# Stick-breaking heads: the value products of two heads in turns of one block instead of one head after the other

## The chip, the cores and the metric

The kernel is one program on the 8 NeuronCores of a Trainium2 chip. Every core computes 64 of the 512 tokens of the output and recomputes for itself what it needs of the tokens before; the cores exchange nothing. The time is device microseconds of the slowest core. Each core has TensorE (PE, with its weight loads listed as PEld), VectorE (DVE), ScalarE (ACT), GpSimd (POOL) and SyncE (SP, which here starts nearly all DMAs). Each engine runs its own instruction queue in order, and they wait for each other through semaphores.

## What is computed

Two layers, float32. Layer 0: RMSNorm, one input projection that feeds four gated-linear-attention heads and eight stick-breaking heads, one output projection, residual, then RMSNorm and a gated convolutional FFN. Layer 1: RMSNorm, sliding-window attention, residual, the same FFN; then a last RMSNorm. The part that matters here:

```python
def stick_breaking(q, k, v):
    """A[t,s] = sigmoid(z_ts) * prod_{s<j<t} (1 - sigmoid(z_tj)), z = q.k/sqrt(D)."""
    ...
        w = jnp.where(mask, jnp.exp(log_beta + suffix), 0.0)
        return jnp.einsum('bhqk,bkhd->bqhd', w.astype(v.dtype), v)
```

The change is in that last product, weights (queries by keys) times values (keys by 64 columns), for 8 heads.

## The kernel before

A core keeps 194 queries of layer 0 (its 64, and 130 before them that layer 1 and the convolutions need) and 512 keys in four blocks of 128. Activations lie with channels on partitions and tokens along the free dimension.

Weights come from HBM in units of 128 x 1024 float32. SP loads a unit into `w_raw` (L557), ScalarE rounds it into `w_hi` (step `hi`, L643), VectorE takes the difference into `w_lo` (step `lo`, L952), and TensorE multiplies high and low parts (L1294 to L1296; in the output projection and the FFN L1301 and L1303). A unit's buffer is given back through `unit_done`.

The order of everything in layer 0's mixer is written out by hand in the list `SEQ0`. Each engine walks the whole list and emits only the steps that are its own, so the list sets the queue order on each engine: for instance `... hi14 pv0 lo14 u11:5-8 cp2 turn3 ae11 hi15 u12:0-3 oh0 lo15 cp3 ol0 pv1 u12:3-8 ...`. The steps around the change, for a head i or a pair i of heads:

- `z`, `sig`, `left`: scores on TensorE (L1377, L1378), sigmoids on ScalarE (L702, L703), running product and weights on VectorE (L1020, L1024).
- `turn`: TensorE transposes the weights of head i into PSUM banks 6 and 7 (L1385, L1388).
- `cp`: ScalarE copies them to `sbW[i % 2]` (L709, L710), with 66 + 128 query columns for each of the key blocks 0 to 2, and 128 for block 3 (its 66 earlier queries see no key there).
- `pv`: TensorE multiplies with the values, for pair i the heads 2i and 2i + 1 (L1397 for the 66 earlier queries, L1401 for the 128 later ones). The stationary operand is a block of values, 128 keys by 64 columns; the moving operand is the block's weights. The result of head 2i goes to partitions 0 to 63 of PSUM, that of head 2i + 1 to partitions 64 to 127; the 66 columns are the last of bank 6, the 128 columns the first of bank 7. It waits for both copies, for the values, and through `weights_banks` for the earlier uses of the two banks.
- `oh`, `ol`: ScalarE (L715) and VectorE (L1028) take the pair's result into the high and low parts of `oc`, the operand of the output projection.
- `go`, `goc`, `gsq`, `gn`, `gln`: linear-attention heads: product on TensorE (L1454), copy (L731), square on VectorE (L1056), sum over the head on TensorE (L1459), logarithm on ScalarE (L735).

The list has pv0 and pv1 among the projections, pv2 behind `go1` and before `gn1`, and pv3 as TensorE's last step of attention. Behind it comes the output projection `out0`: for each of its first two units TensorE does the five blocks that are ready early and then the three late ones (`late`, the last pair of heads and two linear-attention heads), whose operands are VectorE's `gol1` and `ol3`. `mixer_done` holds SP's further loads and ScalarE's further splits, into buffers that overlay the mixer's, until the last pv.

Of the kernel before, what the change touches and what calls it, by code (L numbers as in the profile page):

```python
# [29 lines left out]
P = 128  # L30
# [3 lines left out]
TT = T // P  # L34
# [5 lines left out]
SH, SD = 8, 64  # L40
# [10 lines left out]
WIN0 = WIN1 + HALO  # L51
# [81 lines left out]
QA = WIN0 - P  # L133

W_OFF = (0, WIN0, 2 * WIN0, 3 * WIN0)
# [57 lines left out]
def trunk(nc, xT, w_mix0, w_mix1, w_up, w_up1, w_down0, small, wg2, bias, w_down1, gain_row, out):  # L193
    ctx = ExitStack()
    with ctx:
# [35 lines left out]
        vb, va = xv[:, 0:TT, :], xv[:, TT:KC, :]  # L231
# [3 lines left out]
        sbW = [s0(f"sbW{k}", [P, WN]) for k in range(2)]  # L235
# [70 lines left out]
        flat = ps[:, :, :].rearrange("p b t -> p (b t)")  # L306
# [7 lines left out]
        O_AT = (B_W + 1) * T - QA  # L314
# [974 lines left out]
        def _(pe):  # L1289
            mm = nc.tensor.matmul  # L1290
# [73 lines left out]
            for step in SEQ0:  # L1364
# [4 lines left out]
                name, i = step_of(step)  # L1369
                if name == "ssq":  # L1370
                    sum_squares(0)
                elif name == "z":
                    j, rows = i // 2, slice(SD * (i % 2), SD * (i % 2) + SD)
# [5 lines left out]
                elif name == "turn":  # L1379
                    pe.wait_ge(sb_weight, i + 1)  # L1380
                    weights_banks(pe, step)
                    for k in range(TT):
                        at = W_AT[k // 2] + W_OFF[k] - W_OFF[k // 2 * 2]
# [4 lines left out]
                        ins = nc.tensor.transpose(flat[:, at:at + P], sbG[i % 2][:, k * P:(k + 1) * P], ident[:, :])  # L1388
                    ins.then_inc(sb_turned, 1)
                elif name == "pv":  # L1390
                    pe.wait_ge(sb_w, 2 * i + 2)
                    pe.wait_ge(b_taken, b_before(MIX0.index(("vb", 3)) + 1))
                    weights_banks(pe, step)
                    for hh in range(2):
                        h, rows, w = 2 * i + hh, slice(SD * hh, SD * hh + SD), sbW[hh]
                        for k in range(TT - 1):
                            mm(flat[rows, O_AT:O_AT + QA], vb[:, k, h * SD:(h + 1) * SD], w[:, W_OFF[k]:W_OFF[k] + QA],  # L1397
                               start=k == 0, stop=k == TT - 2)
                        for k in range(TT):
                            at = W_OFF[k] + (QA if k < TT - 1 else 0)  # L1400
                            ins = mm(flat[rows, O_AT + QA:O_AT + WIN0], vb[:, k, h * SD:(h + 1) * SD], w[:, at:at + P],  # L1401
                                     start=k == 0, stop=k == TT - 1)
                    ins.then_inc(sb_pv, 1)
                elif name == "gt":
                    pe.wait_ge(consts, N_CONSTS)
                    pe.wait_ge(b_taken, b_before(MIX0.index(("kg", 2)) + 1))
                    for tt in range(TT):
                        ins = nc.tensor.transpose(ps[0:RANK, B_G, tt * P:(tt + 1) * P], kg[:, tt, GH * GK:KG], ident[:, :])
                    ins.then_inc(g_t, 1)
                elif name == "gz":  # L1410
                    pe.wait_ge(wg2_loaded, 16)
                    pe.wait_ge(g_tcopy, 1)
                    for tt in range(TT):
                        ins = mm(ps[:, B_G + tt // 2, (tt % 2) * 256:(tt % 2) * 256 + GH * GK],
                                 gaT[:, tt * P:(tt + 1) * P], wg2_sb[:, :], start=True, stop=True)
                    ins.then_inc(g_z, 1)
                elif name == "gs":
                    pe.wait_ge(g_log, 1)
                    for tt in range(TT):
                        ins = mm(ps[:, B_G + tt // 2, (tt % 2) * 256:(tt % 2) * 256 + GH * GK], tri16[:, :],  # L1420
                                 gL[:, tt * GH * GK:(tt + 1) * GH * GK], start=True, stop=True)
                    ins.then_inc(g_sum, 1)
                elif name == "gd":
                    pe.wait_ge(g_exp, 1)
                    for tt in range(TT):
                        for p in range(GH // 2):
                            col = p * NCH + 2 * tt
                            ins = mm(ps[:, B_G, col:col + 2], gL[:, tt * GH * GK + p * P:tt * GH * GK + (p + 1) * P],
                                     ind16[:, :], start=True, stop=True)
                    ins.then_inc(g_total, 1)  # L1430
                elif name == "gkv":
# [4 lines left out]
                    for h in (2 * i, 2 * i + 1):  # L1436
                        for c in range(NCH):
                            tok = slice(CHUNK * (c % 2), CHUNK * (c % 2) + CHUNK)
                            ins = mm(ps[GK * (h % 2):GK * (h % 2) + GK, B_G + c % 2, (c // 2) * GV:(c // 2 + 1) * GV],
                                     kg[tok, c // 2, h * GK:(h + 1) * GK], va[tok, c // 2, h * GV:(h + 1) * GV],  # L1440
                                     start=True, stop=True)
                    ins.then_inc(g_kv, 1)
                elif name == "go":
# [4 lines left out]
                    for h in (2 * i, 2 * i + 1):  # L1448
                        rows = slice(GK * (h % 2), GK * (h % 2) + GK)
                        for c in range(NCH - 4, NCH):  # L1450
# [3 lines left out]
                            ins = mm(ps[:, B_G + h % 2, toks], st[i][rows, c, :], qaT[rows, i, toks], start=True, stop=True)  # L1454
                    ins.then_inc(g_o, 1)
                elif name == "gn":
                    pe.wait_ge(g_osq, i + 1)
                    for a in range(2):
                        ins = mm(ps[:, B_G + a, 0:WIN0], ones[:, :], gq[i][:, a, :], start=True, stop=True)  # L1459
# [31 lines left out]
            for m in range(UP):  # L1491
# [5 lines left out]
                if u in WHOLE:  # L1497
                    pe.wait_ge(w_loaded[raw_slot(u)], 16 * loads_to(u))
                    for c in range(KC):
                        pe.wait_ge(xn_ready, c + 1)  # L1500
                        ins = mm(ps[:, m % 4, 0:WIN0], w_raw[raw_slot(u)][:, c * P:(c + 1) * P], xn[:, c, :], start=c == 0,
                                 stop=c == KC - 1)
# [81 lines left out]
            for step in SEQ1:  # L1584
                name, i = step_of(step)
# [216 lines left out]
```

## Time and profile before

| | |
|---|---|
| median of 3 runs | 517.88 us (516.84 to 518.12) |
| span of the profiled execution, core 1 | 512.8 us |
| spans of the 8 cores in it | 505.2 to 512.8 us |
| TensorE busy | 480.9 us, 94% |
| VectorE busy | 374.9 us, 73% |
| ScalarE busy | 347.2 us, 68% |
| DMA | 101.74 MB, mean 198 GB/s |
| pv records on TensorE (L1397, L1401) | 48 and 64 |

The span is one execution on its slowest core; the median of the runs is 5.1 us longer, as it holds what lies around the first and the last instruction. A float32 product appears as two weight loads and two matmul records. Shares of busy time are averages over stages with different bounds, so the rows below are read by place.

### The profile page before, as it was taken

The numbers are of one execution on the slowest core, as the hardware profiler recorded it, in microseconds if no ns is written. First come the engines' busy times: TensorE is split into PE (matmuls) and PEld (weight loads), VectorE is DVE, ScalarE is ACT, GpSimd is POOL, SyncE is SP. The second block draws the span as 40 slices with busy tenths as digits, with TensorE's granted clock in tenths as the row PEclk, the third lists the DMA queues.
The fourth block names the chain that finished last, engine by engine and source line by source line (L and its number), as shares of the span: only waits on it lengthen the run. The fifth ranks groups of instructions, "written<-read, shape, count | busy, mean of one in ns | idle before, by whom it ended". The sixth has DMA issues, their size and how long they took to land.

```text
span 512.8 us, 7765 instructions; the slowest of 8 cores (505.2 to 512.8 us)
## 1 busy us (share of the span) xinstructions
PE 480.9 (94%) x2847; PEld 398.0 (78%) x2847; DVE 374.9 (73%) x650; ACT 347.2 (68%) x572; POOL 17.0 (3%) x38
## 2 busy tenths in 40 slices
PE   6989999999989896999999999999996899999993
PEld 5975768888778796989999999999776555555662
DVE  4953462224562985899999998777796579988995
ACT  6766751514365861878888887556686599888975
POOL 3002030000010100000000000000000000000000
PEclk8896879999989999799999999999999899999997
DMA  7962022313220169699776555899996585999991
GB/s 208 336 232 83 1 84 82 120 46 116 91 82 1 43 208 315 200 305 333 236 226 189 165 165 146 256 272 319 305 337 198 151 243 167 309 336 338 338 319 36
DMA packets 31144, 101.74 MB, mean 198 GB/s; under 512 B 3505, under 2 KB 4674, under 8 KB 31106
## 3 DMA queue, kind: packets, MB, share of 16 engines
q1 hardware_dynamic: 30738, 100.37, 62.8%
q10 hardware_dynamic: 368, 0.87, 0.6%
q8 instruction: 23, 0.38, 0.3%
q14 instruction: 15, 0.12, 0.1%
HBM read 100.96 MB, written 0.26 MB: 197 GB/s over the span
## 4 chain that ended last, share of the span: by engine, by line
PE 66%; DVE 13%; DMA 7%; ACT 6%; SPq 3%; issue 3%; DVEq 0%; ACTq 0%
PE ps L1301 21%; PE ps L1303 10%; PE ps L1294 8%; PE ps L1295 8%; PE ps L1296 8%; DMA w_raw<-w_down 5%; DVE w_lo L952 5%; ACT w_hi L643 3%; PE ps L1532 2%; DMA w_raw<-w_mix 2%; DVE sbA L1020 2%; PE ps L1377 1%; PE ps L1401 1%; DVE rinv L968 1%; SPq L569 1%
## 5 line engine op out<-in xcount | busy, mean ns | idle before, releaser
L952 DVE TENSOR_TENSOR w_lo<-w_raw,w_hi 128x1024 fp32r<-128x1024 f32 (+2 forms) x183 | 208.3, 1159 | 68.9 <-ACT w_hi L643 68.4
L643 ACT ACTIVATE w_hi<-w_raw 128x1024 fp32r<-128x1024 f32 (+2 forms) x183 | 180.8, 1006 | 64.1 <-PE ps L1296 44.1
L1301 PE MATMUL ps<-h_parts,w_hi 128*128 128x388 f32 x336 | 98.6, 364 | 1.2 <-DVE us L1109 1.2
L1303 PE MATMUL ps<-h_parts,w_lo 128*128 128x194 f32 x336 | 85.3, 254 | 0.0
L1301 PEld LDWEIGHTS ps<-h_parts,w_hi 128*128 128x128 f32 x336 | 63.4, 189 | 1.5 <-DVE us L1109 1.4
L1303 PEld LDWEIGHTS ps<-h_parts,w_lo 128*128 128x128 f32 x336 | 64.3, 191 | 0.0
L1301 PE MATMUL ps<-y,w_hi 128*128 128x384 f32 x176 | 50.5, 361 | 0.0
L1303 PE MATMUL ps<-y,w_lo 128*128 128x192 f32 x176 | 44.0, 250 | 0.0
L1294 PE MATMUL ps<-h_hi,w_hi 128*128 128x194 f32 (+1 forms) x112 | 39.0, 349 | 3.0 <-DVE h_lo L991 2.4
L1294 PE MATMUL ps<-w_hi,h_parts 128*66 128x512 f32 (+1 forms) x102 | 41.8, 410 | 0.0
L1295 PE MATMUL ps<-w_lo,h_parts 128*66 128x512 f32 (+1 forms) x102 | 38.4, 376 | 0.0
L1296 PE MATMUL ps<-w_hi,h_parts 128*66 128x512 f32 (+1 forms) x102 | 38.2, 375 | 0.0
L1295 PE MATMUL ps<-h_lo,w_hi 128*128 128x194 f32 (+1 forms) x112 | 36.9, 329 | 0.0
L1296 PE MATMUL ps<-h_hi,w_lo 128*128 128x194 f32 (+1 forms) x112 | 36.7, 327 | 0.0
L1294 PE MATMUL ps<-w_hi,h_hi 128*128 128x512 f32 (+1 forms) x96 | 35.5, 370 | 0.0
L1295 PE MATMUL ps<-w_lo,h_hi 128*128 128x512 f32 (+1 forms) x96 | 34.6, 361 | 0.0
L1296 PE MATMUL ps<-w_hi,h_lo 128*128 128x512 f32 (+1 forms) x96 | 34.5, 360 | 0.0
L1303 PEld LDWEIGHTS ps<-y,w_lo 128*128 128x128 f32 x176 | 33.6, 191 | 0.0
L1301 PEld LDWEIGHTS ps<-y,w_hi 128*128 128x128 f32 x176 | 33.0, 188 | 0.0
L1120 DVE SCALAR_TENSOR_TENSOR cv<-us,par,cv 128x192 f32<-128x192 f32 x88 | 30.6, 402 | 0.0
L1294 PEld LDWEIGHTS ps<-h_hi,w_hi 128*128 128x128 f32 x112 | 22.8, 204 | 9.4 <-issue 4.1
L785 ACT ACTIVATE cv<-us,par 128x192 f32<-128x192 f32 x44 | 21.7, 542 | 6.3 <-DVE us L1109 6.3
(243 smaller groups left out, 828.1 us busy)
## 6 DMA issues: line engine op xcount, KB each, us to landing
w_raw<-w_up SPq DMA_DIRECT2D x88, 512.0 KB, 8.0
w_raw<-w_mix SPq DMA_DIRECT2D x52, 512.0 KB, 6.5
w_raw<-w_down SPq DMA_DIRECT2D x22, 512.0 KB, 9.7
w_raw<-w_down SPq DMA_DIRECT2D x16, 384.0 KB, 3.9
w_raw<-w_down SPq DMA_DIRECT2D x16, 320.0 KB, 3.8
xv<-xT SPq DMA_DIRECT2D x8, 256.0 KB, 7.5
x<-xT SPq DMA_DIRECT2D x1, 776.0 KB, 14.5
bias_sb<-bias ACTq DMA_DIRECT2D x1, 576.0 KB, 10.1
```

Of the source, the lines that this page charges most:

```text
L569: sp.dma_start(wg2_sb[:, :], wg2).then_inc(wg2_loaded, 16)
L643: s.activation(w_hi[split_slot(u)][:, 0:cols], w_raw[raw_slot(u)][:, 0:cols], ACT.Copy).then_inc(w_hi_ready, 1)
L785: s.activation(cv[i % 2][:, k, :], us[i % 2][:, k, HALO:WIN0], ACT.Identity, bias=tap(0, 2 * i + k, 3), scale=tap(0, 2 * i + k, 2)).then_i ...
L952: v.tensor_tensor(w_lo[split_slot(u)][:, 0:cols], w_raw[raw_slot(u)][:, 0:cols], w_hi[split_slot(u)][:, 0:cols].bitcast(F32), ALU.subtract ...
L1020: v.tensor_tensor_scan(A[:, 0:ZN][:, ::-1], A[:, 0:ZN][:, ::-1], sbR[:, :][:, ::-1], 1.0, ALU.mult, ALU.max).then_inc(sb_left, 1)
L1120: v.scalar_tensor_tensor(acc, us[i % 2][:, k, HALO - back:WIN0 - back], tap(0, 2 * i + k, 2 - back), acc, ALU.mult, ALU.add).then_inc(conv ...
L1294: mm(dst, w[0], m[0], start=first, stop=False, skip_group_check=shared)
L1295: mm(dst, w[0], m[1], start=False, stop=False, skip_group_check=shared)
L1296: return mm(dst, w[1], m[0], start=False, stop=last, skip_group_check=shared)
L1301: mm(ps[:, bank, 0:2 * n], w[0], hi_lo.rearrange("p a t -> p (a t)"), start=first, stop=False, skip_group_check=True)
L1303: return mm(ps[:, bank, 0:n], w[1], hi_lo[:, 0, :], start=False, stop=last, skip_group_check=True)
L1532: ins = mm(dst, h_whole[:, k, :], w_raw[raw_slot(u)][:, k * T:(k + 1) * T], start=False, stop=k == WHOLE_KC - 1)
```

## The change

In `pv`, the loop over the two heads was outside and the loops over the key blocks inside: all seven products of the first head, then all seven of the second. Now the heads are the inner loop: block 0 of the first head, block 0 of the second, block 1 of the first, and so on, first for the 66 columns, then for the 128. Operands, destinations, `start` and `stop` marks, waits and the one signal on the last product are the same.

```diff
-                    for hh in range(2):
-                        h, rows, w = 2 * i + hh, slice(SD * hh, SD * hh + SD), sbW[hh]
-                        for k in range(TT - 1):
-                            mm(flat[rows, O_AT:O_AT + QA], vb[:, k, h * SD:(h + 1) * SD], w[:, W_OFF[k]:W_OFF[k] + QA],
-                               start=k == 0, stop=k == TT - 2)
-                        for k in range(TT):
+                    def value_tile(hh, k):
+                        h = 2 * i + hh
+                        return slice(SD * hh, SD * hh + SD), sbW[hh], vb[:, k, h * SD:(h + 1) * SD]
+
+                    for k in range(TT - 1):
+                        for hh in range(2):
+                            rows, w, values = value_tile(hh, k)
+                            mm(flat[rows, O_AT:O_AT + QA], values, w[:, W_OFF[k]:W_OFF[k] + QA], start=k == 0, stop=k == TT - 2)
+                    for k in range(TT):
+                        for hh in range(2):
+                            rows, w, values = value_tile(hh, k)
                             at = W_OFF[k] + (QA if k < TT - 1 else 0)
-                            ins = mm(flat[rows, O_AT + QA:O_AT + WIN0], vb[:, k, h * SD:(h + 1) * SD], w[:, at:at + P],
-                                     start=k == 0, stop=k == TT - 1)
+                            ins = mm(flat[rows, O_AT + QA:O_AT + WIN0], values, w[:, at:at + P], start=k == 0, stop=k == TT - 1)
                     ins.then_inc(sb_pv, 1)
```

## Rows read from the trace of the kernel before

**Rows 1.** The page: the span, and the chain that ended last, by engine
```profile
span 512.8 us, 7765 instructions; the slowest of 8 cores (505.2 to 512.8 us)
...
PE 66%; DVE 13%; DMA 7%; ACT 6%; SPq 3%; issue 3%; DVEq 0%; ACTq 0%
```

**Rows 2.** Chain that ended last, 80 to 210 us, shares by line
```profile
by line: PE ps L1294 13.1%; PE ps L1295 12.5%; PE ps L1296 12.4%; PE ps L1301 9.8%; issue 6.3%; DVE sbA L1020 6.2%; PE ps L1401 4.9%; PE ps L1303 4.4%; DVE sbG L1024 2.6%; PE ps L1439 2.4%; PE ps L1397 2.0%; DVE st L1051 1.9%; DVE xn L1092 
```

**Rows 3.** The same chain around the fourth step: start us, us, what
```profile
178.29 0.44 ACT sbW L710
...
179.04 0.53 PE ps L1397 x6
...
181.30 0.37 PE ps L1301
```

**Rows 4.** Timeline of PE, first step: start us, us, engine, line, operation
```profile
93.61 0.56 PE L1397 MATMUL ps<-sbW,xv 128*64 128x66 f32 x6
94.01 0.71 PE L1401 MATMUL ps<-sbW,xv 128*64 128x128 f32 x5
94.45 0.27 PE L1397 MATMUL ps<-sbW,xv 128*64 128x66 f32 x1
...
94.85 1.04 PE L1401 MATMUL ps<-sbW,xv 128*64 128x128 f32 x8
```

**Rows 5.** Lines 1397 and 1401, core 1: min/median/max ns, first and last start
```profile
L1397 PE MATMUL ps<-sbW,xv x48: 220/222/272, 93.6 to 180.2; 128*64 128x66 f32 x48
...
L1401 PE MATMUL ps<-sbW,xv x64: 270/272/275, 94.0 to 181.0; 128*64 128x128 f32 x64
```

**Rows 6.** Line 1573 durations, then timeline rows of lines 1573 and 1439
```profile
L1573 PE MATMUL ps<-prT,v x16: 272/273/323, 394.5 to 395.9; 128*64 128x128 f32 x16
...
394.54 0.66 PE L1573 MATMUL ps<-prT,v 128*64 128x128 f32 x8
...
123.52 1.59 PE L1439 MATMUL ps<-xv,kg 64*64 64x128 f32 x32
```

**Rows 7.** Timeline of all engines before the second step
```profile
99.57 0.36 DVE L1028 TENSOR_TENSOR oc<-ps,oc 128x194 fp32r<-128x194 f32 x1
...
100.08 0.54 PE L1397 MATMUL ps<-sbW,xv 128*64 128x66 f32 x6
```

**Rows 8.** Timeline around the third step, then line 1459 by itself
```profile
157.88 0.56 DVE L1056 TENSOR_TENSOR gL<-kg 128x388 f32<-128x388 f32 x1 [3.99 <-ACT kg L731]
...
159.46 0.93 PE L1459 MATMUL ps<-gL,ones 128*128 128x194 f32 x4
...
L1459 PE MATMUL ps<-gE,ones x4: 529/532/685, 149.2 to 150.3; 128*128 128x194 f32 x4
L1459 PE MATMUL ps<-gL,ones x4: 325/328/432, 159.5 to 160.1; 128*128 128x194 f32 x4
...
  DVE gE L1056: 1.6, 1
```

**Rows 9.** Timeline behind the fourth step, TensorE and VectorE
```profile
182.81 0.35 DVE L1028 TENSOR_TENSOR oc<-ps,oc 128x194 fp32r<-128x194 f32 x1
...
184.19 0.36 PE L1301 MATMUL ps<-oc,w_hi 128*128 128x388 f32 x1
```

**Rows 10.** Busy by stretch, core 1: us, PE, PEld, DVE, ACT, POOL, clock, DMA, GB/s
```profile
212.00:300.00 88.00, 86.82 (x594) 86.52 (x592) 88.00 (x166) 74.72 (x132) 0.00 (x0) 1.00 0.78 234
...
440.00:500.00 60.00, 59.14 (x249) 35.10 (x247) 54.83 (x116) 50.66 (x89) 0.00 (x0) 1.00 1.00 331
```

**Rows 11.** Core 3: its span, and line 1397 on it
```profile
core 3: 507.9 us, clock 0.971
...
L1397 PE MATMUL ps<-sbW,xv x48: 220/222/272, 87.7 to 174.6; 128*64 128x66 f32 x48
```

**Rows 12.** Busy by stretch, 140 to 157 us, core 1 and then core 4
```profile
140.00:157.00 17.00, 14.88 (x94) 12.23 (x93) 9.61 (x9) 8.50 (x12) 1.76 (x2) 0.90 0.19 64
...
140.00:157.00 17.00, 14.87 (x116) 12.56 (x115) 8.03 (x11) 9.01 (x14) 1.37 (x2) 1.00 0.12 46
```

## The prediction

> **What bounds the kernel now.** I read four views in this order: the page for the whole, the chain of work that ended last around the stick-breaking value products, TensorE's own timeline inside such a product, and then what sits just behind each product on the other engines.
>
> The page [rows 1] gives a span of 512.8 us and, in the chain that ended last, TensorE 66%, VectorE 13% and DMA 7%. That alone doesn't say that a microsecond off TensorE is a microsecond off the end, so the places count. The changed step is `pv` (lines 1397 and 1401), which runs four times, once for each pair of heads. The chain goes through it: lines 1401 and 1397 hold 4.9% and 2.0% of the chain from 80 to 210 us, 9.0 us of 130 [rows 2], which is all four steps at 2.2 us. The chain of the fourth [rows 3] runs from ScalarE's copy of the weights (L710) into pv at 179.04 and out of it at 181.30 into the output projection (L1301). The reader is to see there that the step is entered as soon as its operand is there and left by TensorE itself.
>
> Inside a step [rows 4] is the point of the case. Each float32 product appears as two matmul records. One head's six records of L1397 (66 columns) begin at 93.61 and its eight of L1401 (128 columns) at 94.01. At 94.45, when five of these eight have started, the second head's L1397 records appear between the first head's: two tiles of 64 columns of the array are at work at once. That lasts 0.4 us. From 94.85 the second head's eight L1401 records run alone, x8 in 1.04 us. So in the present order the array works on both heads for only about a fifth of the 2.2 us.
>
> **The change, part by part.** The same products are issued in another order, in the step's old place: 14 a step, seven a head, which are 28 records a step (6 + 8 a head). Nothing is added, no wait, copy, DMA or semaphore is moved, and the one signal stays on the same last product (second head, last block). No other engine and no queue gets another instruction.
>
> Cost of one step now: spacing of the 128-column records is (1.04 - 0.27) / 7 = 0.11 us, with 0.27 us the duration of one [rows 4, 5]. First start to last start is 94.85 + 7 x 0.11 - 93.61 = 2.01 us.
>
> Cost of one step after, if the heads run side by side: a head alone needs 94.01 - 93.61 = 0.40 us for its L1397 records and 7 x 0.11 = 0.77 us to the start of its last L1401 record, 1.17 us; the second head starts behind the first by one short step, which I put at 0.01 us (below). 1.18 us against 2.01: 0.83 us less each, 3.3 us for four.
>
> Is side by side what it will be? The trace of before has the same shape elsewhere. The value products of layer 1 (L1573) [rows 6] write two heads into the two halves of one PSUM bank, 64 columns of the array each; eight records of 128 columns take 0.66 us, where one after the other would take 7 x 0.11 + 0.27 = 1.04. From first to last start that is 0.66 - 0.27 = 0.39 us. Four records on one half need 3 x 0.11 and 0.05 more for the first, which is the longest (323 instead of 273 ns): 0.38. So both halves run at the full rate and start 0.01 us apart, which is my 0.01 us above. Those heads change after four records, not after two. For a change every two records there is L1439 [rows 6], which alternates between two row halves: 32 records in 1.59 us, (1.59 - 0.27) / 31 = 0.043 us each where 0.11 is the rate of one tile. So neither sharing a bank nor handing over every two records costs anything visible where each is shown alone; that both together do not is the extrapolation. Bounds of the unknown: 1.18 us a step at best; at worst no overlap, 0.40 + 8 x 0.11 + 0.40 + 7 x 0.11 = 2.45 us, 0.44 more than now, because the 0.4 us of overlap that exists would go too. I take 1.18, as L1573 is the nearest row in every respect but the turn length.
>
> The rows of L1573 show two heads writing one bank at the full rate of both. The Trainium skill, TensorEngine Tiling, section Restrictions and Gotchas, says that different row tiles can't access the same PSUM bank at once. In this change, unlike today's overlap (66 columns in bank 6 beside 128 columns in bank 7), both heads are always in the same bank; if that rule reached to column tiles, the step would be the serial 2.45 us. By the trace it doesn't, and it stays as a rival.
>
> **Does 0.83 us reach the end, four times?** For each step I look at what is late next.
>
> First and second: here TensorE has little idle time, so whatever it saves moves its own later work. The second starts at 100.08, behind VectorE's L1028 (99.57 + 0.36 = 99.93) [rows 7], which stands in VectorE's queue behind the split of a weight unit (`lo15`), which needs ScalarE's `hi15`, which needs the weight buffer that TensorE gives back with `u11:5-8`, its first work after the first step. All of that moves with the first step, so its saving is whole.
>
> Third: behind it comes L1459 at 159.46, whose other operand is VectorE's L1056, 157.88 + 0.56 = 158.44 [rows 8]. New time 159.46 - 0.83 = 158.63: still later, by 0.19 us. ScalarE's L715 (the first copy of the result) waits for the step itself and moves with it. Whole.
>
> Fourth: TensorE goes into the output projection at 181.3 [rows 3], does ten block products and at 184.19 (2.89 us later, 0.29 us each) needs what VectorE finishes last, L1028 at 182.81 + 0.35 = 183.16 [rows 9], behind a VectorE queue that is busy without a break and doesn't move. New time 184.19 - 0.83 = 183.36: 0.2 us to spare. SP's loads of the last two units of the projection and of what follows wait for this step (lines 485 to 490) and come earlier with it. The cover is thin: if the step gained 0.3 us more, or VectorE were 0.3 us later, what lies over would be lost.
>
> Then the end. Between 212 and 300 us VectorE is busy 88.00 of 88.00 us, and between 440 and 500 the DMA share is 1.00 [rows 10]. Neither is a fixed date: both queues are released by what TensorE finished. The cores of this same run test it. Core 3 starts its last L1397 record 5.6 us ahead of core 1 (174.6 against 180.2) and ends 4.9 us ahead (507.9) [rows 5, 11]. Seven eighths of a lead arrive. The missing eighth of 3.3 us is 0.4; as the two cores also differ in their clock, I keep it in the range, not in the sum.
>
> Sum: 512.8 - 3.3 = 509.5 us for the profiled execution; the runs' median lies 5.1 us above its span (517.88), so 514.6 us.
>
> **Rivals.**
> 1. The serial case: two heads in one bank, or a handover every two records, close the overlap. Against it L1573 and L1439; for it, that no row has both. Place: inside the four steps. Price +0.44 us each, 1.8 us, 519.7 us. The deciding point: a step has 13 handovers, so from 0.83 / 13 = 64 ns for each the gain is gone, and above that it is slower.
> 2. Partly absorbed: the products shrink but the third or the fourth step meets its 0.2 us of cover, or an eighth to a fifth is lost in the DMA-bound end. It leaves 1.6 to 2.8 us, 515.1 to 516.3. For it: the two thin covers. Against: both are just enough by the rows.
> 3. The clock. Core 1's granted clock is 0.90 in 140 to 157 us, core 4's is 1.00 in the same window [rows 12]: at half clock TensorE's L1459 takes 532 ns (median) where it takes 328 otherwise [rows 8]. An average of 0.90 over 17 us is a stretch at the lower of the clock's two levels (1.2 instead of 2.4 GHz) that costs 0.10 x 17 = 1.7 us at most; before it TensorE had waited 1.6 us for VectorE. A shifted kernel may lose or catch such a stretch: 514.6 - 1.7 = 512.9 or 514.6 + 1.7 = 516.3. As core 1 already has one in this part, losing it is the likelier.
> 4. The order changes nothing, because the engine reorders by itself as much as it can: 517.9. Against it: today's second L1401 block runs with nothing beside it.
>
> **How the numbers follow.** Forecast, all of the saving: 0.55. Partly absorbed: 0.17. One low-clock stretch less 0.10, one more 0.06. Nothing: 0.07. Serial: 0.05. A difference of under 0.3% (1.6 us) can't be told from none here. Faster by more than that (under 516.3): 0.55 + 0.10, nearly all of the 0.17, a little of the 0.06: 0.82. Same: the rest of those and the 0.07: 0.13. Slower: 0.05. The range goes from 512.6 (a low stretch less) to 516.6 (absorbed down to 1.3 us): it leaves out the serial case and the case of nothing, 0.12, and a little at either end.
>
> **What would show it.** Right: L1397 and L1401 records of one step alternate from start to end, a step lasts 1.2 to 1.4 us from its first start to that of the next line instead of 2.2, the same TensorE durations of 222 and 272 ns, and the next step's distance shrinks by the same. L1459 after the third step starts about 0.8 us after VectorE's L1056 began. The output projection runs on after its tenth product with no idle time. Wrong inside the step: x8 blocks of L1401 alone, or spacing above 0.055 us for one record. Wrong behind it: an idle TensorE in front of the eleventh product or of L1459, named by VectorE; or a granted clock that differs between the two profiles after 93 us.

## The result, and the profile after

The changed kernel takes 513.47 us (median of 4 runs, 512.42 to 514.21) against 517.57 us (4 runs, 516.84 to 518.12): ratio 0.9924, interval 0.9902 to 0.9946, 4.1 us less. On another chip, 12 runs beside 23 of the kernel before, it came to 0.9960 (0.9931 to 0.9989). The two intervals share 0.9931 to 0.9946; the forecast's 3.3 us of 517.9 are 0.9936. In some executions, whatever the kernel, the cores of one half of the chip show a lower clock and take longer; the ratios and the medians over executions leave these out, and of the profiles only that of `e7_states_too` is of such an execution.

The page after, its span, slowest core's engines and the chain by engine:

```profile
span 511.4 us, 7765 instructions; the slowest of 8 cores (502.4 to 511.4 us)
...
PE 477.9 (93%) x2847; PEld 393.7 (77%) x2847; DVE 374.9 (73%) x650; ACT 347.4 (68%) x572; POOL 16.2 (3%) x38
...
PE 61%; DVE 16%; DMA 9%; ACT 6%; SPq 4%; issue 3%; ACTq 0%; DVEq 0%
```

VectorE and ScalarE do the same work in the same time (374.9 us as before, and 347.4 against 347.2), TensorE is busy 3.0 us less (480.9 to 477.9). (The slowest core is now core 4; lines 1397 and 1401 have become 1401 and 1406, and later lines moved by four: L1459 is L1463, L1573 is L1577.)

TensorE's timeline in the first step of the changed kernel, which answers to [rows 4]:

```profile
94.71 0.57 PE L1401 MATMUL ps<-sbW,xv 128*64 128x66 f32 x12
95.11 1.05 PE L1406 MATMUL ps<-sbW,xv 128*64 128x128 f32 x16
96.09 0.36 PE L1294 MATMUL ps<-h_hi,w_hi 128*128 128x194 f32 x1
```

The mixture of x5, x1, x2 rows has become two rows. Twelve 66-column records take 0.57 us, where six took 0.56; sixteen 128-column records take 1.05 us, where the second head's eight alone took 1.04. The second head costs 0.01 us. Duration of a record: 222 and 272 ns (medians of lines 1401 and 1406), as before.

The third step, timeline of all engines, answering to [rows 8]:

```profile
155.12 0.57 PE L1401 MATMUL ps<-sbW,xv 128*64 128x66 f32 x12
...
155.75 0.56 DVE L1056 TENSOR_TENSOR gL<-kg 128x388 f32<-128x388 f32 x1 [3.09 <-ACT kg L731]
...
156.50 0.93 PE L1463 MATMUL ps<-gL,ones 128*128 128x194 f32 x4
156.83 0.33 ACT L715 ACTIVATE oc<-ps 128x194 fp32r<-128x194 f32 x1 [1.11 <-PE ps L1406]
```

L1463 starts 0.75 us after L1056 began (before: 1.58), and L1056 ends at 156.31: 0.19 us of cover are left (the time by which VectorE is ahead of TensorE's need), the number of the forecast.

The fourth step and the projection behind it, answering to [rows 9]:

```profile
176.09 0.57 PE L1401 MATMUL ps<-sbW,xv 128*64 128x66 f32 x12 [0.80 <-ACT sbW L710]
176.46 1.08 PE L1406 MATMUL ps<-sbW,xv 128*64 128x128 f32 x16
177.47 0.44 PE L1301 MATMUL ps<-oc,w_hi 128*128 128x388 f32 x1
...
179.86 0.35 DVE L1028 TENSOR_TENSOR oc<-ps,oc 128x194 fp32r<-128x194 f32 x1
180.14 0.36 PE L1301 MATMUL ps<-oc,w_hi 128*128 128x388 f32 x1
180.43 0.36 PE L1301 MATMUL ps<-oc,w_hi 128*128 128x388 f32 x1
```

180.43 is the eleventh block product. VectorE's operand for it is there at 180.21 (179.86 + 0.35), and the distance from the tenth is 0.29 us as before: no idle time.

### Where the time went, stage by stage

The slowest core's total is a blunt measure here. In these profiles the cores reach the first value step anywhere between 85.2 and 97.8 us, with the same code up to there, depending on how long their clock was at the lower of its two levels in the first 90 us: in the changed kernel 10 us on core 1, which is there at 86.3, and 31 us on core 0, which is there at 97.3. What follows the first step is almost the same on every core, so the distances between the first records of the stages tell far more. They are the medians over the eight cores of one profile each; where the cores fall into two groups, both are given with their number of cores. "Scores to values" goes from layer 1's first score product to its first value product. The first and third step are 2.01 us before and 1.18 after from first to last start, the second and fourth 1.98 and 1.18.

| kernel | step 1 to 2 | step 2 to 3 | step 3 to 4 | step 4, first to last start | scores to values |
|---|---|---|---|---|---|
| before | 6.47 | 55.6 (3), 57.1 to 57.5 (5) | 21.80 | 1.98 (7), 3.50 (1) | 12.35 (7), 13.90 (1) |
| changed | 5.64 | 54.8 (8) | 20.97 | 1.18 | 13.9 (8) |
| changed, second chip | 5.64 | 54.8 (8) | 20.97 | 1.18 | 13.9 (6), 12.35 (2) |
| e1 repeat in all | 6.52 | 55.6 (8) | 21.84 | 2.05 (4), 3.6 (4) | 12.35 (4), 13.9 (4) |
| e2 turns in steps 1, 2 | 5.64 | 54.8 (7), 56.3 (1) | 21.80 | 1.98 | 12.35 (8) |
| e3 turns in steps 3, 4 | 6.47 | 55.6 (3), 57.2 to 57.5 (5) | 20.97 | 1.18 (7), 2.08 (1) | 13.9 (7), 12.35 (1) |
| e4 turns of two products | 5.69 | 54.8 (7), 56.3 (1) | 21.01 | 1.20 | 13.9 (8) |
| e5 repeat in step 1 | 7.39 | 54.8 (6), 56.4 (2) | 20.97 | 1.18 (7), 2.06 (1) | 12.35 (5), 13.9 (3) |
| e6 repeat in step 4 | 5.64 | 54.8 (8) | 20.97 | 2.93 | 12.35 (7), 13.9 (1) |
| e9 turns in 66 columns only | 6.12 | 55.2 (7), 57.2 (1) | 21.45 | 1.63 (6), 2.9 (2) | 12.35 (7), 13.9 (1) |

The stages not listed agree between all kernels to 0.3 us, but for single cores with a low stretch (fourth step's end to the sum of squares 20.48, from there to the next norm 3.06 + 167.23), except the last, DMA-bound one, which varies from core to core, between 23.9 and 28.7 us over all kernels.

From before to changed: 0.80 to 0.83 us in each of the first three distances and 0.80 in the fourth step, 3.3 us. Two more things happen to the clock, and they cancel. Between steps 2 and 3, five cores of eight had a stretch at the lower level before (it adds 1.5 to 1.9 us) and a sixth had one inside the fourth step (3.50 instead of 1.98 us); none has either after. The window of [rows 12], in which core 1's clock was 0.90 before, is at 1.00 on all eight cores of the changed kernel; on its slowest:

```profile
core 4: us, PE busy (x) PEld busy (x) DVE busy (x) ACT busy (x) POOL busy (x), PEclk, DMA share, GB/s
140.00:157.00 17.00, 14.88 (x124) 12.54 (x124) 9.68 (x10) 9.16 (x14) 1.77 (x2) 1.00 0.20 63
```

In layer 1's attention, between the scores and the values, one core had a low stretch before and all eight have it after (1.5 us). The windows of this second place, changed kernel first, then the one before, in the same stretch of work:

```profile
core 4: us, PE busy (x) PEld busy (x) DVE busy (x) ACT busy (x) POOL busy (x), PEclk, DMA share, GB/s
386.00:391.00 5.00, 4.88 (x29) 4.89 (x30) 2.47 (x5) 2.64 (x9) 0.00 (x0) 0.66 0.09 34
```

```profile
core 1: us, PE busy (x) PEld busy (x) DVE busy (x) ACT busy (x) POOL busy (x), PEclk, DMA share, GB/s
389.70:394.70 5.00, 4.37 (x36) 4.01 (x38) 2.49 (x5) 3.57 (x12) 0.00 (x0) 1.00 0.24 98
```

The granted clock, the number behind POOL's 0.00 (x0), is 0.66 against 1.00. The two halves of the transposes around it, in the changed kernel

```profile
386.12 0.66 PE L1565 MATMUL ps<-ident,pr 128*128 128x128 f32 x4 [2.12 <-DVE pr L1182]
390.97 0.60 PE L1565 MATMUL ps<-ident,pr 128*128 128x128 f32 x4
```

and in the kernel before:

```profile
389.84 0.66 PE L1561 MATMUL ps<-ident,pr 128*128 128x128 f32 x4 [2.12 <-DVE pr L1182]
393.18 0.60 PE L1561 MATMUL ps<-ident,pr 128*128 128x128 f32 x4
```

4.85 against 3.34 us for the same instructions.

Two measures of the whole are used below. One is the time from the first step to the last group product of layer 1 (before the DMA-bound last stage), as the median of the eight cores of a profile. The other is the median span over all cores of all executions of a kernel, beside that of the kernel before on the same chip.

| kernel | first step to last group product | median core span, kernel before beside it |
|---|---|---|
| before | 385.70 | |
| changed, first and second chip | 382.29, 382.30 | 503.8, 507.4 |
| e1 repeat in all | 385.84 | 507.2, 507.2 |
| e2 turns in steps 1, 2 | 382.41 | 503.9, 507.2 |
| e3 turns in steps 3, 4 | 385.61 | 506.6, 507.2 |
| e4 turns of two products | 382.63 | 503.8, 507.2 |
| e5 repeat in step 1 | 382.62 | 507.1, 507.4 |
| e6 repeat in step 4 | 382.40 | 505.0, 507.4 |
| e8 go too | 381.88 | 503.7, 507.4 |
| e10 steps 1, 2 and go | 382.03 | 504.2, 507.4 |

(The changed kernel's spans are those of the second chip, 11 executions beside 23.)

### The profile page after: what moved, and what is told of

The parts are those of the page before. It is cut to its first block, busy times and chain, and to the rows that moved or that the text cites. A ratio compares the mean times of both kernels' runs of the same rounds, so it can differ in the third digit from the quotient of the medians.

```text
span 511.4 us, 7765 instructions; the slowest of 8 cores (502.4 to 511.4 us)
## 1 busy us (share of the span) xinstructions
PE 477.9 (93%) x2847; PEld 393.7 (77%) x2847; DVE 374.9 (73%) x650; ACT 347.4 (68%) x572; POOL 16.2 (3%) x38
## 4 chain that ended last, share of the span: by engine, by line
PE 61%; DVE 16%; DMA 9%; ACT 6%; SPq 4%; issue 3%; ACTq 0%; DVEq 0%
PE ps L1301 21%; PE ps L1303 9%; PE ps L1294 8%; DVE w_lo L952 8%; PE ps L1295 7%; PE ps L1296 7%; DMA w_raw<-w_down 6%; ACT w_hi L643 3%; DMA w_raw<-w_up 2%; DMA w_raw<-w_mix 2%; DVE sbA L1020 2%; PE ps L1377 1%; PE ps L1536 1%; SPq L569 1%; DVE rinv L968 1%
## 5 line engine op out<-in xcount | busy, mean ns | idle before, releaser
L1294 PE MATMUL ps<-w_hi,h_parts 128*66 128x512 f32 (+1 forms) x102 | 42.5, 417 | 0.0
L1296 PE MATMUL ps<-w_hi,h_parts 128*66 128x512 f32 (+1 forms) x102 | 39.0, 382 | 0.0
```

Of the source, the lines that this page charges most:

```text
L1294: mm(dst, w[0], m[0], start=first, stop=False, skip_group_check=shared)
L1296: return mm(dst, w[1], m[0], start=False, stop=last, skip_group_check=shared)
```

## The experiments

The theory: TensorE's time in the four steps is what was gained, all of it arrives at the end, and what is left over or missing is the place in which the clock's lower level falls. The rivals: the gain is something other than the length of the steps, or it is a stretch lost by luck, or part of it is swallowed behind steps 3 and 4.

### The steps made long again

```diff
+                    if True:
+                        for n in range(4):
+                            ins = later(1, n % TT)
                     ins.then_inc(sb_pv, 1)
```

(In these cuts, against the changed kernel, `early(hh, k)` is the 66-column product of head hh, block k, and `later(hh, k)` the 128-column one. The repeated products start their sum anew, so the result is the same.)

> The heads in turns as in the changed kernel, then the last head's four 128-column products are issued a second time (same operands, same result), so that TensorE holds each step for 1.18 + 8 x 0.11 = 2.06 us from first to last start, as before the change (2.01). If the gain is TensorE's time in the four steps and nothing else: 3.3 us + 0.2 more than the changed kernel's gain is lost, so 517.6 us, ratio 1.000 to before, and the low-clock stretch between the second and third step is back on most cores (57.2 us from step to step). Rival, that the gain comes from the results being written in another order, or from the engine's state in the step, with its length of no weight: near 513.5, ratio 0.992.

Measured: ratio 1.0020 (0.9981 to 1.0059); the gain is gone. Timeline of TensorE in its first step, with 24 records of 128 columns instead of 16:

```profile
97.11 0.57 PE L1400 MATMUL ps<-sbW,xv 128*64 128x66 f32 x12
97.51 1.92 PE L1405 MATMUL ps<-sbW,xv 128*64 128x128 f32 x24
```

The distances are those of the kernel before plus 0.05 us, and the median core span is that of the kernel before (507.2). So the length of the steps is the cause, and the turns by themselves, without shorter steps, are worth nothing that shows. One expectation missed: no core had the stretch between steps 2 and 3, which five of eight had before. Instead four cores had one inside the fourth step (3.6 us instead of 2.05), where one core had it before.

### Half of the change each

```diff
+                    if i < 2:
+                        for k in range(TT - 1):
+                            for hh in range(2):
+                                early(hh, k)
+                        for k in range(TT):
+                            for hh in range(2):
+                                ins = later(hh, k)
+                    else:
                         for hh in range(2):
...
+                            for k in range(TT - 1):
+                                early(hh, k)
+                            for k in range(TT):
+                                ins = later(hh, k)
```

The second kernel has `i >= 2` in its place.

> Heads in turns in the first and second step only, the old order in the third and fourth. Theory (each step's 0.83 us arrives, and the position of the work decides where a low-clock stretch falls): the first two steps are shorter by 1.66 us, and as everything up to 150 us lies as in the changed kernel, the stretch between the second and third step stays away (54.8 us from step to step on all cores). 1.66 us, and 1.6 us for the stretch on the slow cores, less what a second stretch in layer 1's attention takes: 514.5 to 516, ratio 0.994 to 0.997. Rival, that only the work counts: 517.6 - 1.7 = 515.9, ratio 0.997, with the stretch still there on about five of eight cores.

> Heads in turns in the third and fourth step only. Theory: 1.64 us less from the steps, and the stretch at half clock between second and third step stays as before the change (57.2 us from step to step on about five of eight cores), as nothing before it is moved: 515.9, ratio 0.997. Rival, that the two thin covers behind these steps (0.2 us) swallow part: the distance from the fourth step's end to the sum of squares is longer than 20.48 us, or from third to fourth step more than 20.97; then 516.5 or more.

Measured: 0.9927 (0.9892 to 0.9963) for the first two, more than the 0.994 to 0.997 expected, though the interval reaches into it; 0.9974 (0.9946 to 1.0003) for the last two. The table splits them: the first saves 0.83 + 0.80 us and has neither stretch, but for one core; the second saves 0.83 + 0.80 us and has both stretches on most cores. In the second the distance from the fourth step's end to the sum of squares stays at 20.48 us, but for the one core with a low stretch there (21.17), and from third to fourth step it is 20.97 on every core, so the covers behind steps 3 and 4 (0.2 us each) hold and the rival falls.

Taken whole, the two halves are not alike, although each takes the same 1.63 us out of TensorE's steps. With the first two steps alone, the last group product is reached 382.41 us after the first step, 0.1 us behind the fully changed kernel, and the median core span falls by 3.3 us (changed kernel: 3.6). With the last two alone it is 385.61 us, 0.1 less than before, and the span falls by 0.6 us. What the clock's stretches take or give, 1.5 to 1.9 us each, is as large as what half of the change saves.

The transposes in the attention of the first kernel on its slowest core, without the stretch there:

```profile
384.24 0.66 PE L1578 MATMUL ps<-ident,pr 128*128 128x128 f32 x4 [2.13 <-DVE pr L1182]
387.58 0.60 PE L1578 MATMUL ps<-ident,pr 128*128 128x128 f32 x4
```

and of the second, with it:

```profile
392.62 0.85 PE L1578 MATMUL ps<-ident,pr 128*128 128x128 f32 x4 [2.12 <-DVE pr L1182]
397.49 0.60 PE L1578 MATMUL ps<-ident,pr 128*128 128x128 f32 x4
```

3.34 against 4.87 us.

### How long a turn may be

```diff
+                    for first in (0, 2):
                         for hh in range(2):
...
+                            for k in range(first, first + 2):
+                                ins = later(hh, k)
```

and the same for the 66-column products.

> The heads take turns of two products (four records) instead of one (two records). If the engine looks only a few records ahead in its queue, as the 0.4 us of overlap before the change suggests (the second head began when three records of the first were still to start), a turn of four records still fits or nearly fits: first to last start 1.18 to 1.5 us a step, and a time within 1.3 us of the changed kernel (513.5 to 514.8). Rival, that every handover has to alternate at once: 1.6 us or more a step, half the gain lost, 515.5.

Measured: 1.23 us in the first and third step, 1.20 in the second and fourth, 0.05 and 0.02 more than with turns of one product; ratio 0.9948 (0.9915 to 0.9982). The first step:

```profile
92.77 0.58 PE L1400 MATMUL ps<-sbW,xv 128*64 128x66 f32 x12
93.17 1.10 PE L1405 MATMUL ps<-sbW,xv 128*64 128x128 f32 x16
```

A turn of four records is nearly as good. The 128-column products head by head (eight records a turn), with turns in the 66-column ones only:

```diff
-                    for k in range(TT):
-                        for hh in range(2):
...
+                    for hh in range(2):
+                        for k in range(TT):
+                            ins = later(hh, k)
```

> Turns only in the 66-column products; the 128-column ones head by head. If the engine starts the other head's records once three of the first head's are still to start, as the trace before shows, first to last start is 0.41 for the 66-column part, 4 x 0.11 to the fifth start of the first head, then 7 x 0.11 and a little for the second head: 1.65 to 1.75 us a step. Rival, that a long turn stops all overlap: 0.41 + 15 x 0.11 = 2.06 us.

Measured: 1.66 us in the first and third step, 1.63 in the second and fourth, at the lower end of the expectation.

```profile
89.52 0.57 PE L1400 MATMUL ps<-sbW,xv 128*64 128x66 f32 x12
89.92 1.53 PE L1405 MATMUL ps<-sbW,xv 128*64 128x128 f32 x16
```

Of the first step's 0.83 us, 0.35 come from the 66-column products being in turns and 0.48 from the 128-column ones. There are only two times, 509.05 and 527.27 us, and they say nothing of its speed.

### Work added, to move the rest

```diff
+                    if i == 3:
+                        for n in range(8):
+                            ins = later(1, n % TT)
```

> The changed kernel, with the last head's four 128-column products issued three times in the fourth step (results the same): TensorE holds that step 16 x 0.11 = 1.75 us longer, and everything behind it is late by as much. By the theory that the place of the work decides on low-clock stretches, the second stretch in layer 1's attention (13.87 us from scores to values instead of 12.35) goes away on most cores, which gives 1.5 us back: about 0.2 us slower than the changed kernel, ratio to before 0.992 to 0.994. Rival, that the second stretch follows from the changed kernel's shorter steps themselves and stays: 1.75 us slower than the changed kernel, ratio 0.996.

The second kernel has `i == 0`.

> The changed kernel, with the last head's four 128-column products issued three times in the first step: 1.75 us longer there, so that everything from the second step to the third lies in time as before the change. Theory: the low-clock stretch between second and third step is back on about half of the cores (57.2 us instead of 54.8 from step to step), the steps keep 1.18 us; 1.75 us slower than the changed kernel plus up to 1.6: ratio 0.997 to 1.000 to before. Rival (the heads in turns keep the clock up by their denser work): 54.8 us on all cores, ratio 0.995 to 0.996.

Measured with the work in the fourth step: the step is 2.93 us, 1.75 longer as meant, and the second stretch in the attention is gone on seven cores of eight. By stages that gives 1.5 of the 1.75 us back: the last group product comes 382.40 us after the first step, against 382.29 without the added work. The slowest core's attention, in which the two halves of the transposes are 3.34 us apart:

```profile
384.03 0.66 PE L1574 MATMUL ps<-ident,pr 128*128 128x128 f32 x4 [2.10 <-DVE pr L1182]
387.37 0.60 PE L1574 MATMUL ps<-ident,pr 128*128 128x128 f32 x4
```

The whole, 0.9966 (0.9931 to 1.0001), is above the range I gave and its interval holds both theories; the median core span, 505.0 us, is 2.4 below that of the kernel before, where the changed kernel's is 3.6 below. So it is one profile that speaks for the theory, not the time. With the work in the first step, the stretch between steps 2 and 3 came back on two cores only, where I expected half (a third core has one in the fourth step), and the stretch in the attention left five cores. The ratio is 0.9976 (0.9948 to 1.0004). The rival of denser work (no stretch at all) is not borne out either.

### The same turns elsewhere

The linear-attention read-out (`go`) does two heads on two row halves of the array, with stationary operands of 128 columns:

```diff
-                    for h in (2 * i, 2 * i + 1):
-                        rows = slice(GK * (h % 2), GK * (h % 2) + GK)
-                        for c in range(NCH - 4, NCH):
+                    for c in range(NCH - 4, NCH):
+                        for h in (2 * i, 2 * i + 1):
+                            rows = slice(GK * (h % 2), GK * (h % 2) + GK)
```

> The changed kernel, and the linear-attention read-out (two heads on two halves of the array's rows, four products each) with its heads in turns as well, in both go steps. By the same mechanism a step of 16 records that takes 1.5 us now goes to about half, 0.8 us; twice 0.7 us, both on the chain. Theory: 1.4 us less, ratio 0.989 to before, give or take 1.5 us for a low-clock stretch. Rival: row halves don't gain from turns of two records when both stationary operands are 128 columns wide (weight loads of 188 ns): no shorter, ratio 0.992.

Measured: 0.9913 (0.9879 to 0.9948). A read-out step goes from 1.60 us,

```profile
153.59 1.60 PE L1458 MATMUL ps<-qaT,st 64*128 64x2 f32 x16
```

in the changed kernel to 1.11 here:

```profile
151.53 1.11 PE L1458 MATMUL ps<-qaT,st 64*128 64x2 f32 x16
```

0.49 us less, where 0.7 was expected, and only one of the two steps counts: from step 2 to step 3 it is 54.3 instead of 54.8 us. The first read-out step is followed by a wait for VectorE, which grows by the 0.50 us that the read-out saves. In the changed kernel, then here:

```profile
148.67 0.93 PE L1463 MATMUL ps<-gE,ones 128*128 128x194 f32 x4 [1.59 <-DVE gE L1056]
```

```profile
145.12 1.66 PE L1463 MATMUL ps<-gE,ones 128*128 128x194 f32 x4 [2.09 <-DVE gE L1056]
```

(The 1.66 us of the second row are a low stretch on that core, one of two that had it between steps 2 and 3.)

> As the one before, and the linear-attention state products (gkv) with the heads as inner loop too: four tiles of 64 x 64 in turns instead of two at a time; 32 records in 1.32 us from first to last start go to 8 x 0.11 = 0.9 us, twice 0.4 us. Theory: 0.8 us less than the kernel with the read-out alone, ratio 0.987 to before, give or take 1.5 us for a low-clock stretch. Rival: the second gkv waits for VectorE's states (0.2 us in the trace of before) and the rest is VectorE's, so that only the first 0.4 us count: ratio 0.988.

```diff
-                    for h in (2 * i, 2 * i + 1):
-                        for c in range(NCH):
+                    for c in range(NCH):
+                        for h in (2 * i, 2 * i + 1):
```

Measured: ratio 0.9943 (0.9917 to 0.9969), not ahead. The state step does shrink. In the changed kernel, then here:

```profile
127.77 1.59 PE L1443 MATMUL ps<-xv,kg 64*64 64x128 f32 x32 [0.24 <-DVE st L1051]
```

```profile
122.79 1.10 PE L1443 MATMUL ps<-xv,kg 64*64 64x128 f32 x32 [0.68 <-DVE st L1051]
```

The wait for VectorE's states in front of it grows from 0.24 to 0.68 us. On the cores without a low stretch, step 2 to 3 is 53.7 us, 0.5 us less than with the read-out alone: of twice 0.49 us one half arrives. Five of the eight cores had a stretch there.

Last, the changed kernel again as a scale, and a kernel built from what seemed the best parts: turns in the first two value steps (as in the half above) and in `go`, old order in the other two.

> The changed kernel itself, once more beside the kernel before on the chip of the next two, as the scale for them: ratio 0.992 to 0.995 by the theory (3.3 us from the four steps, a stretch at half clock lost between second and third step, one more in layer 1's attention). In its trace: steps of 1.18 us, 54.8 us from second to third step and 13.87 us from scores to values on nearly all cores. Rival, that the first measurement's 0.9924 was mostly a stretch lost by luck: 57 us from second to third step on some cores and 12.35 in the attention, ratio above 0.996.

> Heads in turns in the first two value steps and in the read-out steps (go), the old order in the last two value steps. By theory the work behind 150 us then lies 0.5 us earlier than in the kernel with the first two steps alone, which had no second stretch in the attention on any core: if it stays away, 2.15 us from the steps and about 1.6 from the stretch between the second and third step against the kernel before: ratio 0.991 to 0.993, level with or ahead of the changed kernel although 1.1 us more of TensorE's work is left in. Rival, only the work counts: 1.1 us behind the changed kernel.

Measured side by side: 0.9960 (0.9931 to 0.9989) for the changed kernel, 0.9989 (0.9963 to 1.0014) for the built one. The changed kernel's ratio is above the range expected (0.992 to 0.995), at the edge of the rival's, but its trace has nothing of the rival: 54.8 us from step 2 to 3 on all cores and 12.35 in the attention on two only. The built kernel is by its stages what I meant (54.3 us on six cores, 12.35 in the attention on seven), and from the first step to the last group product it takes 382.03 us against 382.30. Its time came out longer all the same: two of its cores had a stretch between steps 2 and 3, and its slowest core reached the first step only at 97.8 us, in a part of the program that both kernels share. The intervals overlap, so whether it is level is not shown; that leaving work in so as to steer the clock would pay is not shown either. No kernel here beats the changed one beyond the intervals; the one with `go` in turns too is the first candidate, by 0.4 us to the last group product.

## Why the prediction was right or wrong

Forecast 514.6 us (512.6 to 516.6), measured 513.47.

**The step.** 1.18 us from first to last start was forecast, and 1.18 measured in all four steps on all eight cores. (The 2.01 us it was set against hold for the first and third step; the second and fourth took 1.98, which makes 3.26 us for the four.) The extrapolation that one bank and a handover every two records together cost nothing held: 0.01 us for the second head. With it the serial rival falls, for column halves: both heads write the same bank in every turn, at full rate. No run here has two row halves write one bank at the same time. The rival in which the order changes nothing falls too.

**The passage to the end.** First and second step: 0.83 and 0.80 us arrive. Third: the cover is 0.19 us, forecast 0.19. Fourth: 0.22 us, forecast 0.20. The kernel with turns in the last two steps only shows the same stage distances without loss. From the first step to the scores of layer 1 the shortest core went from 286.86 to 283.56 us: 3.30.

**The clock.** This is the step that was incomplete. I had a stretch lost at 0.10 and one caught at 0.06, each once and by itself. In fact the one between steps 2 and 3 went from all five cores that had it, a sixth core lost its own in the fourth step, and another came in layer 1's attention on all eight cores, where I hadn't looked. -1.6 and +1.5 us cancel, so that the sum of 3.3 was met is partly luck: it has neither term. The halves of the change show how much luck: 1.63 us of shorter steps came out as 3.3 us with the first two steps and as 0.1 us with the last two, up to the last group product. So a step's 0.80 to 0.83 us reaches the next stage each time, as forecast, but the whole does not grow by 0.83 us with each step. From the first step to the last group product of layer 1 the cores' median went from 385.70 to 382.29 us, 3.4 less, and to 382.30 on the second chip. What the first comparison shows above that (4.1) lies within its interval.

Where a stretch falls follows the place of the work, though no profile shows what triggers it. Between the first step and the end of the fourth, 16 of 24 cores had one with the first two steps at their old length (before 6, e1 4, e3 6), and 2 of 40 with them short and nothing else changed there (changed twice, e2, e4, e6). Between steps 2 and 3 alone it was 10 of 24, five each in two kernels and none in e1, whose stages differ by 0.05 us. With `go` in turns too, two of eight cores each had one again (e8, e10).

For the stretch in layer 1's attention the time from the first step to the scores tells nearly all. It sums what the steps save and what an earlier stretch costs. Over the 96 cores of all profiles but that of e7:

| first step to scores | cores | with the stretch in the attention |
|---|---|---|
| 283.1 to 284.7 | 31 | 29 |
| 284.7 to 286.2 | 35 | 3 |
| 286.8 to 288.0 | 20 | 16 |
| 288.5 to 289.1 | 10 | 0 |

The changed kernel lies in the first row, e6 and all but one core of e2 in the second, six of the eight cores of the kernel before in the last. e2 and e3 save the same in their steps, but on six of the seven cores of e3 that have the stretch an earlier one had put the scores at 286.8 to 287.3 us, the third row; the seventh, at 285.2, is an exception. This grouping was read from the profiles after all runs. No run was made to test it, and nine cores of 96 do not follow it.

**The end of the kernel.** I took from core 3 that seven eighths of a lead arrive. In the changed kernel's profile, core 0, the last to reach the first step (97.3 us), has the shortest last stage (24.0 us), and core 7, early (87.7), the longest (28.7), though core 1, the earliest (86.3), has 26.1: differences between cores tend to shrink there. From first step to end the cores' median fell by 2.6 us (419.3 to 416.7), and by 3.8 against the profile of the second chip (415.5), so a single profile doesn't settle whether a common saving loses a part there. The median core span over all executions on the second chip does fall by 3.6 us, 507.4 to 503.8, so no loss shows; within a microsecond the saving arrives.

## What to carry to other kernels

Where two products use different halves of the array's columns or rows, issue them in turns of one or two products rather than one chain after the other; the engine overlaps only what stands near in its queue, and a turn of up to four records was short enough here. In the profile, look for xN blocks of one tile with nothing beside them, and count the time of one chain, not of both. When a few microseconds are at stake, compare stage distances core by core: without a low stretch they repeat to 0.1 us, while the slowest core's total moves by several from run to run with the clock. And don't read the worth of a change off the total alone: a low stretch that comes or goes with the place of the work can double a saving of 1.63 us or swallow it, as the two halves of this change show.

## What was not expected of the hardware

The overlap is nearly whole with turns of up to four records and in part lost with longer ones: 1.18, 1.23, 1.66 and 2.01 us for the first step with turns of two, four, mixed (two, then eight), and a whole head of 14 records. TensorE does not keep strictly to the order of its queue, other than is said at the start: in the kernel before, the second head's first record starts at 94.45 and the first head's sixth 128-column record, which stands ahead of it in the queue, at 94.55.

The read-out, with stationary operands of 128 columns on row halves, gains less from turns than the value products with 64 columns on column halves: 1.60 to 1.11 us for 16 records, 0.49 us where half of 1.60 - 0.27, from first to last start, would be 0.67. Which of the two differences does it was not tested.

A change of 1.6 us in where the work lies can remove or add a stretch at the lower clock of 1.5 us hundreds of microseconds later, on nearly every core at once: scores to values is 13.9 us on eight and six of eight cores in the changed kernel's two profiles, and 12.35 on seven of eight with 1.75 us of work added in the fourth step.
